# Placing the slices of attention between the products of a convolution stage by columns instead of by count

## What was changed

The work order counts the columns of the convolution's products as they are placed. The next gap is opened only when that count has reached 485 columns for each gap so far and the one to come; at most one gap stands behind a product. The 160 products have 69,632 columns. Nothing else is changed: the items, their order among themselves and every instruction are the same.

```diff
+GAP = 485
...
-    nu, g = len(UNITS), 0
+    nu, g, cols = len(UNITS), 0, 0
...
     for c in range(8):
         for n in range(NCUT):
             for part in range(4):
                 w += [("c", c, n, part)]
...
                 if part == 3:
                     w += [("ce", c, n)]
+
+                cols += CUTS[n][1]
+                if cols < GAP * (g + 1):
+                    continue
                 k = g // 2
                 if g % 2 == 0:
                     w += [("n", unit(k - 1))] if unit(k - 1) else []
                     w += [("s", unit(k))] if unit(k) else []
                     w += [("pv", unit(k - 3))] if unit(k - 3) else []
                 else:
                     w += [("pt", unit(k - 1))] if unit(k - 1) else []
                 g += 1
-    assert (g // 2) - 3 >= nu
+    assert (g - 1) // 2 - 3 >= nu - 1
```

## The program it belongs to

```python
proj = jnp.einsum('bld,de->ble', x, w_in)            # d = 2048
gb, gc, h, z_c, q, k, v, z_a, gate_c, gate_a = jnp.split(proj, SPLIT_OFFSETS, axis=-1)
conv_out, conv_state = short_conv(gc * h, conv_prev, conv_w)   # 3 taps along the sequence
y_c = jax.nn.silu(z_c) * gb * conv_out
o, k_state, v_state = attend_fn(q, k, v)             # window 128, 16 heads of 64, 4 kv heads, ALiBi, sinks
y_a = jax.nn.silu(z_a) * o
merged = (jax.nn.sigmoid(gate_c) * jnp.einsum('blc,cd->bld', y_c, w_conv_out)
          + jax.nn.sigmoid(gate_a) * jnp.einsum('bla,ad->bld', y_a, w_attn_out))
out = jnp.einsum('bld,de->ble', merged, w_out)
y = layer_norm(ALPHA * x + out, ln_g, ln_b)
```

## Baseline

| what | before |
|---|---|
| time, three runs | 2133.5, 1841.93 and 2015.56 us |
| time of the profiled execution | 1842.67 us |
| its span, slowest core | 1841.1 us (all cores 1836.3 to 1841.1) |
| mean granted TensorE clock, each core | 0.997 or 0.998 |
| PE busy | 1798.6 us (98%) |
| VectorE (DVE) busy | 716.6 us (39%) |
| ScalarE (ACT) busy | 449.2 us (24%) |
| first and last product of the convolution stage (L438) | 201.4 and 766.1 us |
| last transpose of attention (L398) | 702.8 us |

### Its profile

The page is one execution under the profiler, slowest core; times in us unless marked ns, Lnnn a source line. Parts: engine busy times, 40 slices in busy tenths (PEclk is TensorE's granted clock), DMA queues, the critical chain, the costliest instruction groups (busy, mean ns, idle before and its releaser), DMA issues.

```text
span 1841.1 us, 29484 instructions; the slowest of 8 cores (1836.3 to 1841.1 us)
## 1 busy us (share of the span) xinstructions
PE 1798.6 (98%) x10384; PEld 944.0 (51%) x10384; DVE 716.6 (39%) x1854; ACT 449.2 (24%) x1124; POOL 164.3 (9%) x191
## 2 busy tenths in 40 slices
PE   6999999999999999999999999999999999999997
PEld 2466654554555545555444444456665555544443
DVE  0000376766666764443212121222222222146666
ACT  0111254555555542111111111111111111003321
POOL 3000000000000000000000000000000000004432
PEclk9999999999999999999999999999999999999999
DMA  9940625302202203322345444536443444576832
GB/s 147 171 71 1 96 41 100 47 11 38 47 1 47 47 1 47 49 35 37 55 77 85 80 69 69 84 65 108 70 67 68 69 70 69 83 192 188 233 129 114
DMA packets 41420, 141.76 MB, mean 77 GB/s; under 512 B 5888, under 2 KB 9472, under 8 KB 38272
## 3 DMA queue, kind: packets, MB, share of 16 engines
q0 software_dynamic: 27440, 97.36, 33.2%
q1 hardware_dynamic: 13840, 42.51, 8.2%
HBM read 218.72 MB, written 22.42 MB: 131 GB/s over the span
## 4 chain that ended last, share of the span: by engine, by line
PE 88%; DMA 3%; DVE 3%; issue 3%; ACT 2%; DVEq 0%; POOL 0%; ACTq 0%; SPq 0%; POOLq 0%
PE ps L449 26%; PE ps L438 20%; PE ps L344 14%; PE ps L457 13%; PE ps L477 11%; DMA QA<-x 2%; PE ps L354 2%; ACT SCR L508 2%; DMA RING<-w 1%; DVE SCR L651 1%; PE ps L398 1%; PE ps L411 1%; PE ps L316 1%; PE ps L371 1%; DVE SCR L696 0%
## 5 line engine op out<-in xcount | busy, mean ns | idle before, releaser
L438 PE MATMUL ps<-XT,RING 128*128 128x512 bf16 (+2 forms) x2560 | 494.2, 347 | 0.0
L449 PE MATMUL ps<-XT,RING 128*128 128x512 bf16 (+2 forms) x2560 | 483.7, 347 | 0.0
L449 PEld LDWEIGHTS ps<-XT,RING 128*128 128x128 bf16 x2560 | 250.5, 98 | 220.1
L438 PEld LDWEIGHTS ps<-XT,RING 128*128 128x128 bf16 x2560 | 241.8, 98 | 208.9 <-issue 11.9
L716 DVE SCALAR_TENSOR_TENSOR SCR<-SCR,ps 128x512 f32<-128x512 f32 (+2 forms) x80 | 48.6, 607 | 481.5 <-PE ps L457 481.5
L775 POOL DMA_DIRECT2D RING<-w x140 | 74.5, 539 | 1267.4 <-PE ps L438 544.4
L508 ACT ACTIVATE SCR<-SCR,nm 128x257 f32<-128x257 f32 (+1 forms) x272 | 133.5, 493 | 169.2 <-DVE nm L636 158.6
L344 PE MATMUL ps<-XT,RING 128*128 128x512 bf16 (+2 forms) x768 | 147.3, 354 | 19.6 <-DMA RING<-w 13.9
L566 ACT ACTIVATE SCR<-ps 128x512 f32<-128x512 f32 (+2 forms) x80 | 42.6, 533 | 426.2 <-PE ps L449 426.2
L457 PE MATMUL ps<-QA,RING 128*128 128x512 bf16 (+2 forms) x640 | 130.7, 347 | 0.0
L457 PE MATMUL ps<-YC,RING 128*128 128x512 bf16 (+2 forms) x640 | 130.7, 347 | 0.0
(11 more groups left out here) (123 smaller groups left out, 1372.0 us busy)
## 6 DMA issues: line engine op xcount, KB each, us to landing
RING<-w POOLq DMA_DIRECT2D x140, 512.0 KB, 6.8
y<-RING SPq DMA_DIRECT2D x16, 1024.0 KB, 5.1
XT<-x SPq DMA_DIRECT2D x17, 512.0 KB, 5.4
YC<-x SPq DMA_DIRECT2D x17, 256.0 KB, 9.6
QA<-x SPq DMA_DIRECT2D x17, 256.0 KB, 9.3
XT<-xt POOLq DMA_DIRECT2D x8, 512.0 KB, 23.5
YC<-w POOLq DMA_DIRECT2D x8, 512.0 KB, 43.0
XT<-wo POOLq DMA_DIRECT2D x2, 2048.0 KB, 28.5
```

Of the source, the lines that this page charges most:

```text
L438: ins = e.matmul(bank(b)[:, 0:w], lhsT=slot(i)[:, kc, :], rhs=xcut(n)[:, kc, :], start=kc == 0, stop=kc == 15)
L449: ins = e.matmul(bank(b)[:, 0:w], lhsT=slot(i)[:, kc, :], rhs=xcut(n)[:, kc, :], start=kc == 0, stop=kc == 15)
```

## Forecast, written ahead of the run

TensorE was taken to bound the convolution stage, resting only in listed waits. Of 9.3 us of waits 8 were taken as gained, under 1 us of new waiting expected: from 1842.7 us to 1834.5 us, range 1828 to 1843.

## Timing with the edit

The edit cost 3.6% of the run time.

The kernel after takes 1907.7 to 1910.4 us where the kernel before takes 1841.9 to 1845.4; the ratio is 1.0358, with a 95% interval of 1.0345 to 1.0371. It is slower by 3.6%. (Executions in which a die ran at a lowered clock, such as the 2133.5 and 2015.6 us of before and the 2053.2 and 2034.7 us of after, are left out of every comparison here.)

The account below looks back on a forecast made before the run.

Parts of the forecast that it names:

- The chain that must finish between two slices is of the same length each time: Convolution stage: attention's chain (PE, VectorE, ScalarE, VectorE, PE) between slices is equally long whatever the product's width, so late behind narrow ones.
- the two waits of 0.69 us: Convolution stage of the kernel before: both waits shown, 0.69 us each, stand behind 256-column products, none behind 384.
- Two products of 256 columns between neighbouring slices give as much as one of 512 columns: First seven channel blocks: slices behind only the first and third 256-column products leave 3.84 us between, as 512-column products give.
- The slices behind products of 384 columns, said to cost nothing: Behind 384-column products nearly every one keeps its slice, claimed to cost nothing in the kernel before.
- 9.3 us of waiting go: PE's waits for the normalisation and copies of P and attention output, 5.1 + 3.5 + 0.7 us, should go, all on the path.
- The way to the other side: Eighth block: VectorE's order stays fuller, a 0.7 us wait at most of 18 slices, 13 us against 9 saved, near 1846 us.

## Review

### Why the prediction was wrong

**The main cause.** The convolution's products come in groups of four, and VectorE does a group's arithmetic once the fourth product is there. Leaving out single slices of attention shifted which slice stands behind which product of a group. The normalisation of the probabilities came to stand behind the fourth product, where VectorE's queue holds the group's convolution arithmetic ahead of it, and the transposes, for which PE needs the normalised probabilities, came one product later instead of two. VectorE could start the arithmetic of 512 columns 0.92 us after the fourth product had ended and needed 4.9 us for both jobs, while PE was back after 4.3 us: with the hand-over to PE that is mostly 1.67 us of waiting behind a product of 512 columns, and 2.5 us or more behind the narrower ones, 57.5 us in 27 waits. With only the two jobs exchanged in VectorE's order the wait vanished and the time went from between 1907.7 and 1910.4 us to a median of 1843.0 us. With the shift alone, slices still one per product, the kernel before went from between 1843.2 and 1846.3 us to 1923.7 and 1925.4 us.

**"The chain that must finish between two slices is of the same length each time": this step failed.** The prediction looked at the width of the product ahead of a slice and at nothing else. What VectorE's queue holds ahead of the normalisation it left out. From the end of a group's fourth product of 512 columns, through the convolution arithmetic, to the scaled probabilities it takes 5.8 us; a normalisation behind a second product has only one multiplication ahead of it that waits for the latest product, and is done 2.4 us after that product's end. In the kernel before, PE came for the result two products later (6.4 us even with products of 384 columns), which hid it everywhere but in the cut of 256 columns. So what the two waits of 0.69 us that the prediction read showed was half of the condition. At the first of them VectorE had the arithmetic of 384 columns to do first and ended the scaling 5.4 us after the fourth product, and PE came after 4.9 us, since the two products between had 256 columns.

**"Two products of 256 columns between neighbouring slices give as much as one of 512 columns": not enough.** Even a full product of 512 columns was 1.67 us too short once the normalisation stood behind the fourth product. Nor do two always lie between: at the edge of the cuts of 384 and 256 columns only one product of 256 stood between the normalisation and its transposes, and PE waited 2.6 us or more there. The slices behind products of 384 columns, said to cost nothing, had one wait of 2.5 us or more in each of the last seven blocks.

**"9.3 us of waiting go": right as a mechanism, but conditional.** With spacing by columns and the normalisations kept off the fourth products, the kernel took 1830.2 to 1834.5 us and PE waited for no slice; the forecast of 1834.5 us (1842.7 less 8 is 1834.7) was in effect that of this kernel. In the kernel as changed only the 4.2 us that the product with v waited were gained.

**The way to the other side was sought in the wrong place.** The prediction's case for a loss was the last of the eight blocks of channels, with 18 waits of 0.7 us. The waits came in all blocks from the second on, four in each and three in the last, and were 1.5 to 3.0 us long.

**The clock was missing from the sum.** PE was busy 19.1 us longer for the same matmuls, 14.2 us of it in the convolution's products (mean 355 ns against 347) and 2.0 us in the transposes. In after's timeline 13 waits are 2.5 us or longer, and in the five microseconds behind 10 of them the mean granted clock was 0.66 to 0.70; a product behind one of them took 4.17 us for 2.77. Behind the 14 waits of 1.5 to 1.7 us it stayed at 1.00. With the waits taken away by the order on VectorE alone, the mean went back to 347 ns. The Trainium skill ("TensorE: Matmul & The Clock Gate", Part 1, What's actually happening) says that the clock has two levels, 1.2 and 2.4 GHz, and the lower one follows idle time. The windows of this trace agree: behind a wait of 2.52 us the granted clock was 0.72 over six microseconds and 0.52 over three of them, with 1.00 on both sides. The span thus grew by 46.8 us of waits, 16 to 17 us of clock, and 2 to 3 us that, by an estimate, PE's rows overlap less because of the waits, 65.9 us in all.

### What to carry to other kernels

Where one list sets the order on several in-order engines, work that is interleaved into it has a phase as well as a rate: before a slot is dropped or moved, write down for each engine what will stand directly ahead of each interleaved piece, and check the one whose operand arrives last. If the pattern of slots changes, drop them in pairs so that the phase stays, or put the job whose inputs are long there ahead of the job that still waits for the latest product. A rule that only counts can hit either phase: here 485 columns for each gap hit the bad one, and 480 would by the work order have missed it. A wait of PE can be charged twice, since the work behind a longer one may run at the lower clock.

### What the runs showed of the hardware that was not expected

Waits of 2.5 us between dense stretches of matmuls were followed by the lower clock in most cases: in the five microseconds behind 10 of the 13 waits of 2.5 us or longer in the kernel after it read 0.66 to 0.70, behind the other three 1.00. Behind its 14 waits of 1.5 to 1.7 us it always read 1.00, and so it did behind the two of 1.0 us in the kernel before. In the kernel before with its first slice left out, so that all later slices stand one product further on, one wait of 2.02 us was followed by 0.66 (a product of 512 columns then took 5.30 us for 3.63), while three waits of 2.5 to 2.6 us were followed by 1.00. So the length of the wait alone does not settle it. Over the ten falls of the kernel after the 16 to 17 us that the clock cost are about 1.6 to 1.7 us each.
